# Loading half of w_out into w_gate's place, with a re-ordered root, rope and high parts, on eight cores

### Which function is being tuned?

```python
h = rmsnorm(x, norm_in_g)
z = h @ w_in
q_lat, kv_lat, k_rope, g_mla, x_rnn, g_rnn = split(z)          # 256, 128, 32, 512, 512, 512
q = (rmsnorm(q_lat, q_norm_g) @ w_q_b).reshape(heads=8, 96)    # 64 nope + 32 rope
kv = (rmsnorm(kv_lat, kv_norm_g) @ w_kv_b).reshape(heads=8, 128)
y_mla = chunk_causal_attention(concat(q_nope, rope(q_pe)), concat(k_nope, rope(k_rope)), v)
xr = causal_depthwise_conv(x_rnn, conv_w, conv_b)
r, i = sigmoid(xr @ w_rg_a + b_a), sigmoid(xr @ w_rg_x + b_x)   # 8 blocks of 64
a = exp(-8 * r * softplus(-lru))
u = sqrt(1 - a**2) * (i * xr)
y_rnn = scan(h_t = a_t * h_{t-1} + u_t)
y_mla = rmsnorm(y_mla, out_norm_mla_g) * silu(g_mla)
y_rnn = rmsnorm(y_rnn, out_norm_rnn_g) * silu(g_rnn)
x = x + concat(y_mla, y_rnn) @ w_out
out = rmsnorm(x, final_norm_g)
```

### Which lines change?

Nothing is computed otherwise, apart from where one factor is multiplied in. In parts:

1. `w_out`'s halves change places: the RNN half is loaded into slabs 0 to 3, over the first half of `w_gate`, and its load waits only for a new semaphore `g_half_done`, set when `own_gates` has done slab k = 3. The attention half goes to slabs 4 to 7, after `g_ready`.
2. `own_gates` is cut as 0-3, 3-5, 5-6, 6-8 in place of 0-2, 2-4, 4-5, 5-8.
3. The high parts of `w_out` are made after other steps of ACT: RNN half T1, T3, S4, T7 (before T3, T4, T5, T6), attention half S6, T11, T12, T13 (before T8, S6, T10, T12). `square_states` stands behind T5 in place of T1, and the step SSR moves from group 1 to group 2. The gate's tanh stands behind `probs_hi(0)`. POOL makes `wo_l` of the first RNN slab ahead of the product `yr`.
4. POOL: `rope_keys(late)` stands ahead of the root (`latent_scale`) of the late tiles.
5. DVE: `scan(0)` stands behind `latT_l`; `scan(3)` is cut in two halves of 512 tokens, behind the row maximum of S3 and behind `probs_lo(2)`; ACT's `decays(3)` stands ahead of the copies `qstack` and `kstack`.
6. The factor `half_rstd` goes into `rstd_m` at the end, so `gate_rinv` is not made; the reciprocal of the sums stands behind `probs_lo(4g)`.
7. Slab 0's `h_l` pass stands ahead of slab 1's passes; the first slab of `x_late(2)` stands ahead of `spread_rstd`.
8. `ssm`, the sum for `rstd_m`, is reduced ahead of the last `value_gains`.

```diff
@@ -64,7 +64,7 @@
             steps += [("PV", v - 1)]
-        if g == 1:
+        if g == 2:
@@ -328,9 +329,9 @@
         load(wv[:, :], a["w_v"], wq_in)
-        sync.wait_ge(g_ready, 1)
         for i, half in enumerate((slice(NC, 2 * NC), slice(0, NC))):
-            load(w_out[:, half, :], a["w_out"][half].rearrange("k p n -> p k n"), wout_in[i])
+            sync.wait_ge(g_ready if i else g_half_done, 1)
+            load(w_out[:, NC * i:NC * i + NC, :], a["w_out"][half].rearrange("k p n -> p k n"), wout_in[i])
@@ -383,10 +384,11 @@
                     sum_squares()
-                if k >= 1:
-                    pe.wait_ge(h_lo, k + 1)
+                if k != 1:
+                    behind = max(k - 1, 0)
+                    pe.wait_ge(h_lo, behind + 2)
                     for c in tiles:
-                        mm = x_pass(k - 1, c, 2 * c, 1, (0, 1), False, k == KD)
+                        mm = x_pass(behind, c, 2 * c, 1, (0, 1), False, k == KD)
@@ -402,14 +404,15 @@
-        def x_late(c):
+        def x_late(c, ks):
...
                 pe.wait_ge(bc_copied, 2)
-            for k in range(KD):
+            for k in ks:
...
                     mm = x_pass(k, c, 2 * c, n, (0, 1), k == 0, k == KD - 1 and n == 1)
-            mm.then_inc(x_ready, 1)
+                    if k == KD - 1 and n == 1:
+                        mm.then_inc(x_ready, 1)
@@ -492,6 +495,8 @@
                                    start=(k == 0), stop=(k == KD - 1))
+                if k == KD // 2 - 1:
+                    mm.then_inc(g_half_done, 1)
@@ -594,7 +599,7 @@
             pe.wait_ge(hsq_done, NC)
-            pe.wait_ge(gT_copied, 1)
+            pe.wait_ge(ymT_lo, 1)
@@ -615,7 +620,7 @@
                 for p, cols in [(half, slice(HALF * half, HALF * half + HALF))] if kind == "R" else list(enumerate(PIECES))[half:2 * half + 1]:
-                    for n, (l, r) in enumerate(passes(y_h[:, c, :], y_l[:, c, :], wo_h[k], wo_l[:, k, :])):
+                    for n, (l, r) in enumerate(passes(y_h[:, c, :], y_l[:, c, :], wo_h[k], wo_l[:, (k + NC) % (2 * NC), :])):
@@ -623,10 +628,11 @@
         x_early()
+        x_late(2, range(0, 1))
         spread_rstd()
-        x_late(2)
+        x_late(2, range(1, KD))
         rnn_gates(0)
-        x_late(3)
+        x_late(3, range(KD))
@@ -643,16 +649,16 @@
         rnn_gates(3)
-        own_gates(0, 2)
+        own_gates(0, 3)
         transpose_latents()
-        own_gates(2, 4)
+        own_gates(3, 5)
...
         transpose_key_stack()
-        own_gates(4, 5)
+        own_gates(5, 6)
...
             if kind == "O":
-                own_gates(5, KD)
+                own_gates(6, KD)
@@ -782,13 +788,13 @@
             act.wait_ge(scan_done, c + 1)
-            act.activation(wo_h[NC + c][:, :], w_out[:, NC + c, :], ACT.Copy).then_inc(wo_hi, 1)
+            act.activation(wo_h[NC + c][:, :], w_out[:, c, :], ACT.Copy).then_inc(wo_hi, 1)
...
             act.wait_ge(yr_done, c + 1)
-            act.activation(wo_h[c][:, :], w_out[:, c, :], ACT.Copy).then_inc(wom_hi, 1)
+            act.activation(wo_h[c][:, :], w_out[:, NC + c, :], ACT.Copy).then_inc(wom_hi, 1)
@@ -840,23 +846,24 @@
         act.activation(latT_h[:, :], pair(6), ACT.Copy).then_inc(latT_hi, 1)
+        decays(3)
...
         act.activation(kstack[:, :], pair(0)[0:STACK, :], ACT.Copy).then_inc(kstack_ready, 1)
-        decays(3)
...
         roots((3,))
-        hi_after = {("T", 3): 0, ("T", 4): 1, ("T", 5): 2, ("T", 6): 3}
-        value_hi_after = {("T", 8): 0, ("S", 6): 1, ("T", 10): 2, ("T", 12): 3}
+        hi_after = {("T", 1): 0, ("T", 3): 1, ("S", 4): 2, ("T", 7): 3}
+        value_hi_after = {("S", 6): 0, ("T", 11): 1, ("T", 12): 2, ("T", 13): 3}
...
             kind = step[0]
-            if kind == "O":
+            if step == ("T", 0):
+                probs_hi(0)
...
                 act.activation(gate[:, :], pair(4), ACT.Tanh, scale=half_rstd[:, :]).then_inc(gtanh_done, 1)
-            elif step == ("T", 1):
-                probs_hi(1)
+            elif step == ("T", 5):
+                probs_hi(5)
@@ -987,6 +994,18 @@
+        def scan_half(c, half):
+            cols = slice(HALF * half, HALF * half + HALF)
+            if half == 0:
+                dve.wait_ge(scaled_pool, POOL_SCALED.index(c) + 1)
+                before = 0.0
+            else:
+                dve.wait_ge(half_scanned, 1)
+                before = mh[c][:, HALF - 1:HALF]
+            dve.tensor_tensor_scan(mh[c][:, cols], ra[c][:, cols], xr[c][:, cols], before, ALU.mult, ALU.add).then_inc(
+                scan_done if half else half_scanned, 1)
@@ -997,18 +1016,20 @@
+        def reciprocal_sums(g):
+            dve.wait_ge(p_ready, 2 * g + 2)
+            dve.reciprocal(rinv[:, 2 * g:2 * g + 2], rsum[:, 2 * g:2 * g + 2]).then_inc(inverted, 1)
...
-            dve.wait_ge(p_ready, 2 * g + 2)
-            after(dve.reciprocal(rinv[:, 2 * g:2 * g + 2], rsum[:, 2 * g:2 * g + 2]))
-            after(dve.tensor_scalar(gate_rinv[:, 2 * g:2 * g + 2], rinv[:, 2 * g:2 * g + 2], half_rstd[:, :], None, ALU.mult))
+            dve.wait_ge(inverted, g + 1)
...
                 c = slice(VD * hh, VD * hh + VD)
-                ins = dve.scalar_tensor_tensor(ymn[:, c], ps[:, 5, c], gate_rinv[:, 2 * g + hh:2 * g + hh + 1],
+                ins = dve.scalar_tensor_tensor(ymn[:, c], ps[:, 5, c], rinv[:, 2 * g + hh:2 * g + hh + 1],
@@ -1082,28 +1103,36 @@
         dve.tensor_tensor(latn_l[:, :, :], latf[:, :, :], f32(latn_h[:, :, :]), ALU.subtract).then_inc(latn_lo, 1)
-        scan(0)
...
         dve.tensor_tensor(latT_l[:, :], pair(6), f32(latT_h[:, :]), ALU.subtract).then_inc(latT_lo, 1)
+        scan(0)
+        reset(3)
...
         scan(1)
-        reset(3)
...
             if kind == "O":
-                for c in POOL_SCALED:
-                    scan(c)
+                scan(2)
...
                 row_max(step[1])
+                if step[1] == 3:
+                    scan_half(3, 0)
...
                 probs_lo(step[1])
+                if step[1] == 2:
+                    scan_half(3, 1)
+                if step[1] % UNITS == 0:
+                    reciprocal_sums(step[1] // UNITS)
...
             elif kind == "YT":
+                if step[1] == GROUPS - 1:
+                    dve.wait_ge(ysq_done, GROUPS)
+                    dve.tensor_reduce(ssm[:, :], ssq_m[:, :], AX.X, ALU.add).then_inc(ssm_ready, 1)
@@ -1111,8 +1140,6 @@
             elif step == ("YT", GROUPS - 1):
-                dve.wait_ge(ysq_done, GROUPS)
-                dve.tensor_reduce(ssm[:, :], ssq_m[:, :], AX.X, ALU.add).then_inc(ssm_ready, 1)
@@ -1144,9 +1171,11 @@
-        def rstd(dst, ssq, n, width, ready):
+        def gated_rstd(dst, ssq, width, ready):
             after(pool.tensor_scalar(dst, ssq, 1.0 / width, EPS, ALU.mult, ALU.add))
-            pool.tensor_tensor(dst, dst, minus_half[:, 0:n], ALU.pow).then_inc(ready, 1)
+            after(pool.tensor_tensor(dst, dst, minus_half[:, 0:1], ALU.pow))
+            pool.tensor_tensor(dst, dst, half_rstd[:, :], ALU.mult).then_inc(ready, 1)
@@ -1191,7 +1220,7 @@
             pool.wait_ge(wo_hi, c + 1)
-            pool.tensor_tensor(wo_l[:, NC + c, :], w_out[:, NC + c, :], f32(wo_h[NC + c][:, :]), ALU.subtract).then_inc(wo_lo, 1)
+            pool.tensor_tensor(wo_l[:, c, :], w_out[:, c, :], f32(wo_h[NC + c][:, :]), ALU.subtract).then_inc(wo_lo, 1)
@@ -1221,30 +1250,30 @@
         stack(qst, rope_q[:, :, :], (0, 1, 2), qmask.rearrange("p (o m) -> p o m", o=1).to_broadcast((P, H, 2)), qst_ready)
+        rope_keys(late)
...
         latent_scale(r_kv[:, late], rstd2[:, late], ssq_kv[:, late], late, KVR, 1.0, rkv_ready)
-        rope_keys(late)
...
             scale_input(c)
+        output_lo(0)
...
         for c in range(NC):
+            pool.wait_ge(scan_done, c + 1)
...
             split(yr_h[:, c, :], yr_l[:, c, :], yr[:, c, :], yr_hi, c + 1, yr_lo)
-        for c in range(NC):
+        for c in range(1, NC):
...
         pool.wait_ge(ssr_copied, 1)
-        after(pool.tensor_scalar(rstd_r[:, :], ssq_r[:, :], D / RNN, EPS, ALU.mult, ALU.add))
-        after(pool.tensor_tensor(rstd_r[:, :], rstd_r[:, :], minus_half[:, 0:1], ALU.pow))
-        pool.tensor_tensor(rstd_r[:, :], rstd_r[:, :], half_rstd[:, :], ALU.mult).then_inc(rstdr_ready, 1)
+        gated_rstd(rstd_r[:, :], ssq_r[:, :], RNN / D, rstdr_ready)
...
             pool.wait_ge(wom_hi, c + 1)
-            pool.tensor_tensor(wo_l[:, c, :], w_out[:, c, :], f32(wo_h[c][:, :]), ALU.subtract).then_inc(wo_lo, 1)
+            pool.tensor_tensor(wo_l[:, NC + c, :], w_out[:, NC + c, :], f32(wo_h[c][:, :]), ALU.subtract).then_inc(wo_lo, 1)
         pool.wait_ge(ssm_ready, 1)
-        rstd(rstd_m[:, :], ssm[:, :], 1, H * VD, rstdm_ready)
+        gated_rstd(rstd_m[:, :], ssm[:, :], H * VD, rstdm_ready)
```

7 lines of the change are left out of this document (4 added, 3 removed).

### What did one profiled run look like?

The page is one execution under the profiler, slowest core; times in us unless marked ns, Lnnn a source line. Parts: engine busy times, 40 slices in busy tenths (PEclk is TensorE's granted clock), DMA queues, the critical chain, the costliest instruction groups (busy, mean ns, idle before and its releaser), DMA issues.

```text
span 176.6 us, 2343 instructions; the slowest of 8 cores (168.0 to 176.6 us)
## 1 busy us (share of the span) xinstructions
PE 157.2 (89%) x846; PEld 123.5 (70%) x846; DVE 117.7 (67%) x176; ACT 103.8 (59%) x161; POOL 78.3 (44%) x99
## 2 busy tenths in 40 slices
PE   7849999979999999999999768999959979799960
PEld 7727888937858885976993436658848869599850
DVE  2549999157996728450373899999705896927761
ACT  4369796215109614958759946984768759733031
POOL 3065528299000005207714998230019999950121
PEclk9975999999999999999999999999996999999997
DMA  4799999599800027000000000006999000000002
GB/s 113 168 368 277 339 304 276 129 302 326 309 4 0 0 26 271 6 0 0 2 0 4 0 0 0 0 0 206 280 292 384 29 0 4 2 0 0 2 0 119
DMA packets 10219, 20.04 MB, mean 113 GB/s; under 512 B 1760, under 2 KB 6112, under 8 KB 10208
## 3 DMA queue, kind: packets, MB, share of 16 engines
q1 hardware_dynamic: 10064, 19.87, 36.0%
q10 hardware_dynamic: 144, 0.03, 0.1%
HBM read 19.37 MB, written 0.52 MB: 113 GB/s over the span
## 4 chain that ended last, share of the span: by engine, by line
PE 63%; DMA 11%; POOL 8%; DVE 7%; ACT 6%; issue 2%; SPq 1%; POOLq 0%; ACTq 0%; DVEq 0%
PE ps L348 24%; DMA w_out<-w_out 7%; PE ps L619 6%; PE ps L540 6%; PE ps L458 6%; DMA x_raw<-xT 4%; PE ps L493 4%; PE ps L567 3%; PE ps L428 3%; DVE gate_rinv L1004 2%; PE ps L437 2%; PE ps L552 2%; PE ps L474 2%; POOL rope_k L1168 1%; PE ps L403 1%
## 5 line engine op out<-in xcount | busy, mean ns | idle before, releaser
L348 PE MATMUL ps<-h_h,wx_h 128*128 128x512 f32 x60 | 18.9, 417 | 2.5 <-ACT h_h L678 2.5
L348 PE MATMUL ps<-h_h,wx_l 128*128 128x512 f32 x64 | 19.6, 407 | 0.0
L998 DVE TENSOR_TENSOR ptl<-ps,pth 128x256 fp32r<-128x256 f32 x32 | 12.0, 417 | 11.1 <-ACT pth L767 11.1
L348 PE MATMUL ps<-h_l,wx_h 128*128 128x512 f32 x64 | 19.2, 406 | 0.0
L458 PE MATMUL ps<-wl,h_h 128*128 128x320 f32 x64 | 17.8, 353 | 0.0
L348 PEld LDWEIGHTS ps<-h_h,wx_h 128*128 128x128 f32 x60 | 11.8, 200 | 6.5 <-POOL wx_h L1143 2.9
L348 PEld LDWEIGHTS ps<-h_h,wx_l 128*128 128x128 f32 x64 | 12.7, 201 | 2.7
L493 PE MATMUL ps<-w_gate,h_own 128*128 128x512 f32 x32 | 14.5, 595 | 0.0
L348 PEld LDWEIGHTS ps<-h_l,wx_h 128*128 128x128 f32 x64 | 12.5, 197 | 2.7
L458 PE MATMUL ps<-wl,h_l 128*128 128x160 f32 x64 | 14.1, 241 | 0.0
L678 ACT ACTIVATE h_h<-x_raw,par 128x1024 fp32r<-128x1024 f32 (+2 forms) x10 | 9.8, 976 | 7.0 <-DMA x_raw<-xT 7.0
(11 more groups left out here) (204 smaller groups left out, 412.9 us busy)
## 6 DMA issues: line engine op xcount, KB each, us to landing
w_gate<-w_gate SPq DMA_DIRECT2D x2, 2048.0 KB, 12.8
w_out<-w_out SPq DMA_DIRECT2D x2, 2048.0 KB, 14.6
x_raw<-xT SPq DMA_DIRECT2D x7, 512.0 KB, 10.4
wx_raw<-w_x SPq DMA_DIRECT2D x8, 128.0 KB, 9.2
wx_raw<-w_x SPq DMA_DIRECT2D x2, 512.0 KB, 13.4
w_ql<-w_ql SPq DMA_DIRECT2D x1, 1024.0 KB, 15.1
wq<-w_q SPq DMA_DIRECT2D x1, 768.0 KB, 4.8
wl_raw<-w_lat SPq DMA_DIRECT2D x1, 640.0 KB, 16.9
```

Of the source, the lines that this page charges most:

```text
L348: mm = pe.matmul(ps[:, b + half, :], l[:, k, P * c:P * c + P], r[:, k, HALF * half:HALF * half + HALF], start=(first and n == 0), stop=last)
L998: dve.tensor_tensor(ptl[v % 3][:, c], ps[:, 2 + v % 2, c], f32(pth[v % 3][:, c]), ALU.subtract).then_inc(pt_lo, 1)
```

### How fast was the old version?

| | |
|---|---|
| median of 3 runs | 178.89 us (177.45 to 179.32) |
| profiled execution: time | 178.49 us |
| profiled execution: span of the slowest core (core 6) | 176.6 us |
| spans of the eight cores | 168.0 to 176.6 us |
| busy in core 6: PE, DVE, ACT, POOL | 157.2, 117.7, 103.8, 78.3 us |
| mean granted TensorE clock, core 6 | 0.965 |

### What was predicted before the run?

TensorE bounds most of it, with slow cores losing time in the head and to `w_out`: 178.5 - 5.1 - 1.7 - 0.8 - 0.9 - 2.5 - 2.2 + 1.0 = 166.3, median 0.4 above, 166.7 us; range 164 to 170.5.

### Faster or slower?

Change in run time: -6.3%.

The changed kernel takes 167.22 us, the median of four runs (166.93 to 169.48), against 178.33 for the kernel before on the same chip: a ratio of 0.9371, with a 95% interval of 0.9297 to 0.9444. The profiled execution took 167.01 us, 11.5 less than that of before.

The account below looks back on a forecast made before the run.

Parts of the forecast that it names:

- w_out, 5.1: Behind the scores in slow cores: loading the RNN half earlier removes the stall, slow clock and first `gate_rinv` wait, 5.1 us.
- Ahead of T0, 1.7: Between gates and T0: PE's waits for `latf` and `kst` go and the exponentials are ready earlier, 1.7 us (0.7 to 2.2).
- Middle of the attention, 0.8: Ahead of T8 and T12: waits for an exponential behind a `wo_h` copy on ACT go, 0.8 us (0 to 0.8).
- The folded factor, 0.9: At YT1: PE's wait behind `gate_rinv`, slow where POOL was at work, goes, 0.9 us.
- `h_l` pass first, 1.15: In the head: slab 0's four matmuls fill PE's idle time ahead of slab 1, 1.15 us gained (0.4 in core 7).
- First slab of `x_late(2)`, 1.35: In the head: six matmuls go under the root, where PE was idle ahead of `diag`, 1.35 us gained.
- Clock in the head, 2.2: From 12 to 18 us in core 6: with less idle time the TensorE clock stays up, 2.2 us gained.
- rival 1: The clock falls in the head all the same on at least one core; 2.2 us lost, 168.9; chance 0.2.
- My threshold: Ahead of slab 1: idle waits of 0.77 and 1.77 us kept the upper clock, 1.98 and 2.46 had it lowered.
- New waits, 1.0 against it: In the attention: steps stand closer, so `scan_half` ahead of `probs_lo(2)` and `probs_lo(3)`, and `square_states` ahead of S4, cost 1.0 us.
- Rival 2: DVE and POOL hold each other at the first maximum and a scan half; 0.9 + 2.3 lost, 169.9; chance 0.1.
- Rivals 3 and 4: (3) Slow cores keep 2.1 to 3 of the 5.1, 169 to 170, chance 0.07; (4) RNN half's load late, slower, 0.03.

Follow-up runs that it names:

- the repeat: The changed kernel timed once more with no edit, against the kernel before: 167.31 us, ratio 0.946.
- filler: Six matmuls on constants, result unused, put ahead of slab 0's `h_l` pass in the changed kernel: 165.64 us; with the two scan edits as well, 164.42 us.

### Why the prediction came out as it did

The time forecast was 166.7 and 167.2 was measured. It is the sum that is near, in part by luck; of its terms some are right by the runs, one is right in its effect and wrong in its mechanism, and one is far too large. Forecast against measured, of the profiled executions, 12.2 in all against 11.5:

| stretch | forecast | measured |
|---|---|---|
| to the start of the scores | 1.0 + 2.5 + 2.2 = 5.7 | 4.34 |
| scores to T0 (1.7 less the 1.0 above) | 0.7 | 1.03 |
| T0 to the end, `w_out` | 5.1 | 5.05 |
| T0 to the end, the rest | 0.8 + 0.9 - 1.0 = 0.7 | 1.08 |

The 1.0 in the first row is the part of the 1.7 that falls ahead of the scores: waits of 0.89 and 1.94 less the third slab's 1.8. The first row hides two errors of opposite sign. The last RNN gates start at 92.62 in core 6 of before and at 89.78 in core 7 now, so the head gave 2.84, not 4.7 (1.15 + 1.35 + 2.2). From there to T0 2.53 was gained, not 1.7. With 0.4 more behind T0 the terms that were too small make up for two thirds of the head's 1.9.

- **w_out, 5.1.** Right, and shown from both sides: the swap alone makes all cores alike at 59.2 us, and the load late again brings the wait back. The upper bound, taken from a core of the same execution that did not wait, was the right one; the stall alone would have given 2.1. The landing near 115 was near enough, about 109.7 in core 7, whose head was earlier; the spare was 6 us. The load's 11.5 us were those of a core served late: in its neighbour, core 7 of before, ACT began its first `wo_h` 8.8 us behind the issue and had not waited.
- **Ahead of T0, 1.7.** By the timelines T0 stood 25.3 us behind the start of the last gates in core 6 of before and stands 22.8 behind it in core 7 now: 2.5, the term was too small by 0.8. (The prediction put T0 of before at 118.1; it stood at 117.93.) The waits ahead of `latf` and `kst` went, as said. "The maximum moves little" missed: reckoned from the start of the last gates, the first maximum ended 0.9 earlier, 20.3 us behind it and not 21.2. I had put the scans at the lengths of before; the new order changed which of them lie beside POOL's product, `scan(1)` from 4.45 to 2.28 and `scan(0)` from 2.54 to 3.33. The wait ahead of T0 was 0.58, released by the exponential, with 0.9 forecast.
- **Middle of the attention, 0.8.** The waits ahead of T8 and T12 are gone in all cores.
- **The folded factor, 0.9.** Its wait is gone. Against the old order 0.9 was a little low, 1.1 by the fold alone in a core without the wait for `w_out`. The forecast missed what the other moves do to it: they put POOL's low parts next to it, and undone there it costs 2.2 at the full clock and up to 4.9 with the clock that falls behind it. Read as "what if this part weren't there", the term was under-sized by two to five times.
- **`h_l` pass first, 1.15.** The step that failed. I let the four matmuls fill the idle stretch of core 6, in which the low part was there more than 1 us ahead of slab 1. In most cores the two are ready nearly together: with the pass first it starts at 10.57 to 11.63 in the repeat, and with the pass back behind, slab 1 starts at 10.86 to 11.96, so little idle time lies between for it to fill. In core 7 of the changed kernel PE also met a later slab sooner and waited 0.89 for its `wx_h`, at 14.61. Undone the pass costs 0.2 in clean cores.
- **First slab of `x_late(2)`, 1.35.** Right: 1.29 by the idle row that comes back, 1.5 by the start of the scores.
- **Clock in the head, 2.2, "I expect the clock to stay up".** In the profiled execution core 7 kept 1.00 from 9 to 18 us, but with 1.35 and 0.2 for the two other terms of the head, 1.3 of its 2.84 are left for the clock, an estimate, not 2.2. And the step itself doesn't hold: core 5 of that execution had 0.50 from 9 to 12 us, and three cores of the repeat fell. What rival 1 says happened in all eight profiled executions with the pass first and no filler, in one to three cores of each, at 1.3 to 2.1 us on a core (in the repeat) that wasn't always the last. My threshold, an idle stretch between 1.77 and 1.98, was read from two rows and doesn't stand: 1.82 lowered the clock, 2.73 didn't. With the filler it stayed up in every core of two executions.
- **New waits, 1.0 against it.** 0.90 at PV2 and 0.34 at SSR make 1.24. The first is at a place that the prediction named; the second, for DVE's `ymT_l`, is not. Moving the scan halves shows the first to be their doing.
- **Rival 2** happened in small: the first half of `scan(3)` took 1.68 beside POOL's low part of `w_out` (117.16 to 119.55) where the second took 1.27, and PE waited 0.90 at PV2 for what was queued behind it. By the Trainium skill, "SBUF — State Buffer", section "SBUF: two separate sides", either engine can be the one that is held, whoever comes second; the trace agrees, with the product `gate_rinv` on 128 x 2 values held for 2.38 us by POOL's low part, and POOL's second product `xr`, which started 0.23 behind `scan(1)`, stretched to 4.20. Its first one, of 3.36, was beside DVE's own `xr` instruction for its first 1.1 us (98.73 to 100.43) and held the scan behind it. The same holds for the 3.35 of the earlier trace rows, which the prediction puts beside the scan of 4.45: POOL's product came first there, and the scan was the one held.
- **Rivals 3 and 4** did not happen. Asked for early, the load took 10 us, and asked for at the old place 11.36 at most; nothing came near 29.

Three things stay open. The rest between T0 and the end, 1.08, has 0.45 in idle time of PE by the windows of core 7 in both kernels (4.22 and 3.77 idle); the other 0.6 is in its busy time, and no run takes it apart. The rope's part is 0.7 in a clean core and 1.9 by the medians. And how the head's 2.84 divides between the clock and the slabs' arrival in these two cores rests on the estimate above.

### What carries over to other kernels?

Where cores with one program differ, subtract the fast core's stretch from the slow one's: that gives a stall with all that follows it, which the idle row alone undercounts (5.05 against 2.10). When an order moves, re-price every DVE instruction by what POOL does beside it in the new place, as the same instruction cost 0.22 or 2.38 here. And a forecast that the clock stays up needs the worst core of several executions, not the wait of one.

### What did the runs show that I had not expected?

- Six matmuls of no use, 1.26 us of TensorE's time, made the kernel about 1.6 us faster by the medians: with them the granted clock was 1.00 in 16 of 16 core records from 6 to 21 us, without them it was below 0.9 in 16 of 64.
- The clock is also lost far from the head. Behind a wait of 2.0 us ahead of YT0, six of eight cores fell, to 0.56 in core 2, and two did not, cores 1 and 5, with the same wait to 0.02 us. That raised the price of the wait from 2.2 to as much as 4.9 us.
- The wait for `w_out` moved with its first user: at the old time of the load, PE stood up to 2.29 us with the copies behind T3, and up to 6.41 with them behind T1.
- Which cores lose by the load isn't chance alone. Wherever both halves were asked for at the end of the gates, exactly one core of each pair 0 and 1, 2 and 3, 4 and 5, 6 and 7 got its half late: cores 0, 3, 4 and 6 before, 0, 3, 4 and 7 with the fold alone, 0, 2, 4 and 6 with the late load. What makes the two cores of a pair differ isn't shown.
